# A decoder block on eight cores: the token mixer is planned one and a half FFNs ahead, on three residual sets

## The chip, the cores and the metric

The kernel runs on all 8 cores of one Trainium2 chip, two dies of four cores. Each core has five engines that run their own instruction streams: TensorE (PE) for matmuls, VectorE (DVE), ScalarE (ACT), GpSimd (POOL) and SyncE (SP), which here only issues DMAs. The cores don't talk to each other: each takes two of the sixteen sequences. The time is the device time of the slowest core, in microseconds.

## What is computed

One layer: a mixer (a convolution group and a gated linear attention group side by side) and a SwiGLU FFN, each with a residual. D is 1024, a sequence has 2048 tokens behind 16 meta tokens. The reference, cut:

```python
h = jnp.concatenate([meta, x], axis=1)
u = rms_norm(h, norm_mix_g[l]) @ w_in[l]
c_val, c_gate, q, k, v, g, gate_lr = jnp.split(u, split_idx, axis=-1)
y_conv = conv_group(c_val, c_gate, conv_w[l], ...)   # GLU, causal depthwise conv (31), LayerNorm, silu
y_gla = gla_group(q, k, v, g, gate_lr, ...)          # chunked linear attention, state carried along the sequence
h = h + jnp.concatenate([y_conv, y_gla], axis=-1) @ w_out[l]
h = h + swiglu(rms_norm(h, norm_ffn_g[l]), w_ffn_gate[l], w_ffn_up[l], w_ffn_down[l])
y = rms_norm(h, norm_final_g)
return y[:, N_META:]
```

## The kernel before

A core's 4096 tokens are cut into 8 blocks of 512 (T), each of four tiles of 128 tokens (NT). A block goes through `mixer` (L610) and then `ffn` (L1113). Its residual lies in SBUF as h[set][tile], and there are two sets: the mixer of block b+1 uses one while the FFN of block b uses the other.

**A mixer** is a list of units, each a Python function that adds instructions, with a cost. In order: load x into h (L629, on SP's queue) and take its row statistics; normalize and transpose four tiles into xT (bf16; by PE for blocks 0 and 1, by a DMA transpose on ACT's queue for the others, L599); four GLU units, which write vT and start 32 small copies vT to rep (L714) that lay the convolution's taps side by side; the gate's low-rank projection (`gate_z`, L660). This much is called the first half below. Then: values v_tm, convolution (L767), LayerNorm of its output and the decay scans, k and q, the attention's scores, states (S, Rbd on POOL, L983) and outputs (`o_tile`, L1015), output gates (`gate_tile`, L1000), and eight units of the output projection, which add to h; at the end each tile of h is normalized for the FFN and transposed into x2T. LayerNorm's mean and scale hold two of the three mtmp buffers until `ln_apply(3)` (L898) has run on POOL; the outputs' squares (ACT, L1033) need one as well. Block 0 also carries the meta tokens.

**An FFN** has 22 gate and up units of 16 matmuls each (L1126, counted at L605, the shared helper; tanh on ACT L1129, two products on DVE L1130 and L1132) and 12 down units (L1146, 176 matmuls). `final` then takes the row statistics of h, scales it (L1176) and stores it (L1179, on SP's queue); it stands at the end of the list, so it runs as the next FFN begins.

**Weights** are 48 tiles of 128 x 2048 in bf16. They come through two rings of four slots, one for the mixer, one for the FFN (block 0's v and g tiles also take the FFN ring). The first use of a tile reads it as float32 from wpack through POOL's queue (L427), which converts it, and SP stores the bf16 copy to scratch (L429); every later use reads the copy on SP's queue (L425). A slot is refilled when `wdone` is called for the tile in it.

**Order.** All operations are added to a planner. The plan is mixer 0 alone, then each FFN b merged with mixer b+1 by `merge` (L242), whose units lie between 10% and 85% of the FFN's cost (SPREAD). The place in the plan is an operation's rank. `schedule` (L143) then simulates all engines with modelled costs and gives each engine a fixed order: of the operations that are ready, the one of the lowest rank goes first. The order of an engine, and of its DMA queue, is fixed from then on; on the chip each instruction waits for its semaphores in that order. `mps` (L404) hands out PSUM banks 4 to 7 to mixers; banks 0 to 3 belong to the FFN.

Of the kernel before, what the change touches and what calls it, by code (L numbers as in the profile page):

```python
# [14 lines left out]
D = 1024  # L15
# [6 lines left out]
NT = 4  # L22
# [6 lines left out]
DMA_RATE, DMA_LAT = 380e3, 3.0  # L29
SPREAD = (0.1, 0.85)  # L30
# [6 lines left out]
class Buf:  # L37
    def __init__(self, name, psum=False):
        self.name = name
        self.lw = None  # L40
        self.rd = []
        self.psum = psum

# [16 lines left out]
class Meter:  # L60
# [7 lines left out]
    def __getattr__(self, name):  # L68
        def f(*args, **kw):
# [31 lines left out]
class Prog:  # L101
# [8 lines left out]
    def add(self, eng, fn, R=(), W=(), dkey=None):  # L110
# [32 lines left out]
    def schedule(self):  # L143
# [15 lines left out]
        while n < len(self.all):  # L159
# [17 lines left out]
            if o.dma:  # L177
                dma_free = max(dma_free, free[e]) + o.nbytes / DMA_RATE
                end = dma_free + DMA_LAT + (2.5 if o.dkey[0] == "h" else 0.0)
            else:  # L180
                end = free[e]
# [60 lines left out]
def merge(main, side, f0, f1):  # L242

    mt = sum(c for c, _ in main)
    st_ = sum(c for c, _ in side)
    out, done, i = [], 0.0, 0
    sdone = 0.0
    for c, fn in main:
        while i < len(side) and mt and done / mt >= f0 + (f1 - f0) * sdone / st_:
            out.append(side[i][1])  # L250
            sdone += side[i][0]
            i += 1
        out.append(fn)
        done += c
    out.extend(fn for _, fn in side[i:])
# [3 lines left out]
def build_program(nseq, seqlen):  # L259
# [9 lines left out]
    pre_d = din("pre", [128, D])  # L269
# [14 lines left out]
    with es:  # L284
# [3 lines left out]
        h = [[sb(f"h{s_}_{t}", [128, D]) for t in range(NT)] for s_ in range(2)]  # L288
# [28 lines left out]
        stb = sb("stb", [128, 6, NT])  # L317
# [36 lines left out]
        def build(wseq):  # L354

            P = Prog()
            Bh = [[Buf(f"h{s_}_{t}") for t in range(NT)] for s_ in range(2)]
            Bxn = [Buf(f"xn{i}") for i in range(3)]
            Bst = [Buf(f"st{i}") for i in range(2 * NT)]
            Bstb = [Buf(f"stb{t}") for t in range(NT)]  # L360
# [13 lines left out]
            Bcs = Buf("cs")  # L374
# [5 lines left out]
            Bvtm = [Buf(f"vtm{t}") for t in range(NT)]  # L380
            Bsg = [Buf(f"sg{i}") for i in range(2)]
            Blr = Bsg[0]
            Bsc = [Buf(f"sc{i}") for i in range(2)]
# [33 lines left out]
            order, stored, loaded = ([], []), set(), [0, 0]  # L417
# [23 lines left out]
            def wdone(r, k=1):  # L441
# [3 lines left out]
                for _ in range(k):  # L445
# [24 lines left out]
            gain(gmix, g_mix_d, "gm")  # L470
            P.add("sp", lambda e: e.dma_start(out=h[1][3][:], in_=pre_d), W=[Bh[1][3]], dkey="h1_3")
            for t in range(NT):
                P.add("sp", lambda e, t=t: e.dma_start(out=h[0][t][:], in_=xin[t * 128:(t + 1) * 128, :]),
                      W=[Bh[0][t]], dkey=f"h0_{t}")
# [829 lines left out]
```

How the kernel before makes its waits and increments, by code:

```python
    def emit(self, eng_name, eng, esem, dsem):  # L214
        seen = {}
        for b in self.ops[eng_name]:
            waits = {}
            for a in b.deps:
                if not self._needs_wait(a, b):
                    continue
                if a.dma:
                    s, v = dsem[a.dkey], (self.dcount[a.dkey] if a.dkey.startswith("const") else a.dval)
                else:
                    s, v = esem[a.eng], a.ticket
                k = id(s)
                if k not in waits or waits[k][1] < v:
                    waits[k] = (s, v)
            for k, (s, v) in waits.items():
                if seen.get(k, 0) >= v:
                    continue
                seen[k] = v
                eng.wait_ge(s, v)
            if b.fn is None:
                continue
            ins = b.fn(eng)
            if b.dma:
                ins.then_inc(dsem[b.dkey], 16)
            elif b.sig:
                ins.then_inc(esem[eng_name], 1)
```

## Time and profile before

| | |
|---|---|
| three runs shown, us | 1619.42, 1628.24, 1702.89 (median 1628.24) |
| the profiled execution, span of its slowest core, us | 1625.9 (all cores 1613.7 to 1625.9) |
| PE busy | 1473.5 us, 91% |
| DVE / ACT / POOL busy | 50% / 32% / 12% |
| mean granted clock of TensorE | 0.974 |
| DMA moved | 294.45 MB, 181 GB/s |
| mixer 0 alone, FFN 0, FFN 1, FFN 2 to 6 (each), FFN 7 and the end, us | 157.6, 194.4, 193.3, 189.9, 130.9 |

How to read the rows: L605 is line 605 of the kernel; `out<-in` names what an instruction writes and reads. A busy PE counts matmuls, whose ends are modelled; PEld is the loading of weights into the array, which overlaps it. The clock is the share of full speed that TensorE was granted: it is 1.0 or 0.5 at any time, 2.4 or 1.2 GHz, and the figure of a stretch is a mean. The DMA share is the mean busy share of the core's 16 DMA engines. "A <- B" means that A waited, and B's end released it. In the views by stage a row gives start:end, the length, the busy time (and instructions) of PE, PEld, DVE, ACT and POOL, then the clock, the DMA share and GB/s. SPq, ACTq and POOLq are the engines' queues at work on issuing DMAs.

### The profile page before, as it was taken

What the parts mean: (1) busy time and instruction counts of PE and PEld (TensorE: products, weight loads), DVE (VectorE), ACT (ScalarE), POOL (GpSimd) and SP (SyncE); (2) the same over time, 40 slices, a digit from 0 to 9 for tenths busy, and PEclk for the clock granted to TensorE, in tenths of its full rate; (3) what the DMA queues carried; (4) which work ended last, traced back from release to release, by engine and by line L of the source; (5) the groups of instructions that cost most, each with busy time, mean ns of one, the idle gap of its engine ahead of it and who ended that gap; (6) DMA issues with size and microseconds to landing.
All of it is one profiled execution on the core that took longest, in us unless ns stands there. A gap on an engine that the chain in (4) does not pass through costs nothing.

```text
span 1625.9 us, 26606 instructions; the slowest of 8 cores (1613.7 to 1625.9 us)
## 1 busy us (share of the span) xinstructions
PE 1473.5 (91%) x7992; PEld 676.4 (42%) x8066; DVE 810.4 (50%) x1833; ACT 513.8 (32%) x808; POOL 190.8 (12%) x221
## 2 busy tenths in 40 slices
PE   2766999988999979999999988999899999999995
PEld 2333444433444434443444433444344434444442
DVE  5256436644366542754437553566427544475523
ACT  3354243222342224413162222522244131622111
POOL 1050114100040001300040000400013000400000
PEclk9887999999999999999999999999999999999998
DMA  9991899988635875367653776437853676537651
GB/s 211 249 224 52 191 261 200 216 240 222 148 135 165 240 191 159 126 189 242 160 168 123 202 223 161 151 130 218 248 159 125 186 246 161 167 132 193 199 164 65
DMA packets 144171, 294.45 MB, mean 181 GB/s; under 512 B 63264, under 2 KB 80032, under 8 KB 144032
## 3 DMA queue, kind: packets, MB, share of 16 engines
q1 hardware_dynamic: 85008, 253.82, 48.9%
q0 software_dynamic: 7056, 25.23, 9.8%
q10 hardware_dynamic: 51968, 13.70, 5.8%
q8 instruction: 69, 1.13, 0.3%
q14 instruction: 70, 0.57, 0.1%
HBM read 245.70 MB, written 41.94 MB: 177 GB/s over the span
## 4 chain that ended last, share of the span: by engine, by line
PE 71%; DMA 12%; DVE 6%; issue 5%; ACT 2%; ACTq 2%; SPq 2%; POOL 1%; DVEq 0%; POOLq 0%
PE ps L605 48%; PE ps L1146 17%; DMA xT<-xn_tm 5%; DMA wring<-wsc 3%; PE ps L767 2%; DMA wsc<-wring 2%; SPq L714 1%; DVE xn_tm L581 1%; PE ps L674 1%; ACTq L599 1%; ACTq L714 1%; DMA h_2<-xin 1%; DMA gng<-gla_norm_g 1%; DMA wring<-wpack 1%; DVE ftmp L1130 1%
## 5 line engine op out<-in xcount | busy, mean ns | idle before, releaser
L605 PE MATMUL ps<-x2T,wring 128*128 128x512 bf16 x2816 | 639.5, 385 | 38.8 <-DMA wring<-wsc 20.1
L605 PEld LDWEIGHTS ps<-x2T,wring 128*128 128x128 bf16 x2816 | 273.4, 99 | 392.7 <-issue 85.1
L1146 PE MATMUL ps<-wring,actT 128*128 128x512 bf16 x1368 | 312.8, 380 | 5.4 <-DMA wring<-wpack 3.3
L1130 DVE SCALAR_TENSOR_TENSOR ftmp<-ftmp,ps 128x512 f32<-128x512 f32 x176 | 120.1, 685 | 209.2 <-ACT ftmp L1129 206.7
L1129 ACT ACTIVATE ftmp<-ps 128x512 f32<-128x512 f32 x176 | 103.9, 594 | 361.1 <-PE ps L605 255.2
L1146 PEld LDWEIGHTS ps<-wring,actT 128*128 128x128 bf16 x1408 | 136.8, 98 | 163.5 <-issue 5.7
L605 PE MATMUL ps<-xT,wring 128*128 128x512 bf16 x768 | 173.0, 381 | 19.5 <-DMA xT<-xn_tm 10.2
L983 POOL TENSOR_TENSOR Rbd<-S,emid 64x256 bf16<-64x256 f32 x64 | 45.2, 705 | 909.9 <-ACT emid L817 851.3
L1132 DVE SCALAR_TENSOR_TENSOR actT<-ftmp,ps 128x512 bf16<-128x512 f32 x176 | 119.3, 685 | 46.4 <-PE ps L605 39.4
L605 PEld LDWEIGHTS ps<-xT,wring 128*128 128x128 bf16 x768 | 74.5, 98 | 113.7 <-issue 27.7
L605 PE MATMUL ps<-wring,yT 128*128 128x512 bf16 x503 | 116.8, 380 | 1.7 <-DVE sto L551 0.9
L605 PE MATMUL ps<-wring,xT 128*128 128x512 bf16 x496 | 113.4, 379 | 1.6 <-issue 1.1
L605 PEld LDWEIGHTS ps<-wring,yT 128*128 128x128 bf16 x512 | 49.7, 98 | 59.7 <-issue 2.4
L707 DVE SCALAR_TENSOR_TENSOR vT<-mtmp,ps 128x512 bf16<-128x512 f32 x32 | 22.0, 688 | 105.3 <-issue 60.8
L605 PEld LDWEIGHTS ps<-wring,xT 128*128 128x128 bf16 x512 | 48.9, 98 | 58.3 <-issue 3.4
L767 PE MATMUL ps<-rep,wcv 128*32 128x512 bf16 x1024 | 58.4, 380 | 2.3 <-DMA rep<-vT 1.8
L1139 DVE TENSOR_TENSOR h_0<-h_0,ps 128x512 f32<-128x512 f32 x16 | 10.9, 684 | 97.2 <-PE ps L1146 97.2
L427 POOL DMA_DIRECT2D wring<-wpack x48 | 26.0, 544 | 223.4 <-PE ps L605 154.4
L697 ACT ACTIVATE mtmp<-ps 128x512 f32<-128x512 f32 (+1 forms) x36 | 20.1, 561 | 97.4 <-PE ps L605 87.3
L1169 ACT ACTIVATE xn_tm<-h_0 128x1024 bf16<-128x1024 f32 x8 | 8.5, 1058 | 128.1 <-DVE h_0 L1139 128.1
L902 POOL TENSOR_TENSOR rep<-rep,mtmp 128x512 f32<-128x512 f32 x32 | 41.0, 1282 | 26.1 <-ACT mtmp L792 22.9
L809 DVE TENSOR_TENSOR_SCAN csb<-ones,spb 128x128 f32<-128x128 f32 x64 | 27.2, 425 | 33.3 <-ACT spb L799 27.7
(191 smaller groups left out, 1260.6 us busy)
## 6 DMA issues: line engine op xcount, KB each, us to landing
wring<-wsc SPq DMA_DIRECT2D x336, 512.0 KB, 4.6
wring<-wpack POOLq DMA_DIRECT2D x48, 512.0 KB, 10.6
wsc<-wring SPq DMA_DIRECT2D x48, 512.0 KB, 10.2
rep<-vT SPq DMA_DIRECT2D x240, 67.5 KB, 2.8
h_0<-xin SPq DMA_DIRECT2D x8, 512.0 KB, 9.2
h_1<-xin SPq DMA_DIRECT2D x8, 512.0 KB, 10.2
h_2<-xin SPq DMA_DIRECT2D x8, 512.0 KB, 10.1
h_3<-xin SPq DMA_DIRECT2D x8, 512.0 KB, 10.9
```

What stands on the lines that cost most here:

```text
L427: P.add("pool", lambda e: e.dma_start(out=dst, in_=wpack[tile]), R=after, W=[B_], dkey=f"wp{sl}")
L605: ins = e.matmul(pt_ap, lhsT=lhs(kc), rhs=rhs(kc), start=(kc == 0), stop=(kc == KC - 1))
L707: P.add("dve", lambda e, pv=pv, th=th: e.scalar_tensor_tensor(out=vT[:, c, 32:32 + T], in0=th[:], scalar=1.0, in1=pv[:], op0=ALU.add, op1= ...
L714: P.add("act" if bi == 0 and g % 2 else "sp", lambda e, s_=s_, g=g, c0=c - 1: e.dma_start(out=rep[s_ * 32:(s_ + 1) * 32, c0:c0 + 2, g, :], ...
L767: ins = e.matmul(pcv[g * 32:(g + 1) * 32, :], lhsT=wcv[:, c, g, a, :], rhs=rep[:, c, g, 4 * a:4 * a + T], start=(a == 0), stop=(a == 7))
L809: P.add("dve", lambda e, i=i: e.tensor_tensor_scan(out=cs4[:, i, :], data0=ones[:], data1=sp4[:, i, :], initial=0.0, op0=ALU.mult, op1=ALU ...
L902: P.add("pool", lambda e: e.tensor_tensor(out=y, in0=y, in1=mu[:], op=ALU.subtract), R=[Bycv[c], Bmu], W=[Bycv[c]])
L983: P.add("pool", lambda e, t=t, hh=hh, rows=rows: e.tensor_tensor(out=Rbd[rows, t, :, hh, :], in0=S[rows, sl[t], :, :], in1=em2[rows, :, t] ...
L1129: P.add("act", lambda e: e.activation(out=th[:], in_=pg[:], func=AF.Tanh, scale=0.5), R=[Bpg], W=[Bth])
L1130: P.add("dve", lambda e: e.scalar_tensor_tensor(out=th[:], in0=th[:], scalar=1.0, in1=pg[:], op0=ALU.add, op1=ALU.mult), R=[Bpg, Bth], W=[ ...
L1132: P.add("dve", lambda e: e.scalar_tensor_tensor(out=actT[:, j, :], in0=th[:], scalar=0.5, in1=pu[:], op0=ALU.mult, op1=ALU.mult), R=[Bpu, ...
L1146: ins = e.matmul(ps[t][:], lhsT=actT[:, j, t * 128:(t + 1) * 128], rhs=wd3[:, j - j0, :], start=(j == 0), stop=(j == NJ - 1))
```

## The change

It gives the residual a third set and replans the order. A mixer is cut behind `gate_z`: its first half (PART1) lies between 64% and 96% of the FFN two blocks ahead, its second half (PART2) between 1% and 60% of the FFN one block ahead, and the norm for the FFN with its transposes (LATE) between 69% and 88% of that FFN. That norm takes the statistics of all four tiles, does one Newton iteration for the four together (`norm_all`) and then applies it tile by tile; before, each tile had its own. The four x loads of a block (LOAD) lie between 22% and 50% of the FFN two blocks ahead; the final statistics, scalings and stores of block b between 0.5% and 20% of FFN b+1. Both kinds of DMA go to POOL's queue, except the last block's stores. For mixer 0 the cut is behind q; what follows runs side by side with mixer 1's first half, which uses PSUM banks 0 to 3, the FFN's ftmp buffers and the FFN's weight ring; mixer 1's x is loaded beside mixer 0's earlier part and mixer 2's beside its later part.

To make room, tiles share memory: values in vT (in x2T for block 0), scores in spb (x2T), output gates and lrT in csb, y_tm in k_in, and mtmp has two buffers. At the start gmix is loaded behind the first x tile, the meta rows are 16 instead of 128, the first weight loads no longer wait for x, and the convolution's weights are built in four pieces. Waits of the convolution's copies are recorded more narrowly (A), a ring slot is refilled as soon as the tiles held before it are freed, and the planner's costs are new: a matmul 2.4 ns more, a DMA's latency 2.6 us, its occupation by kind.

```diff
--- before.py
+++ after.py
@@ -26,8 +26,9 @@
-DMA_RATE, DMA_LAT = 380e3, 3.0
-SPREAD = (0.1, 0.85)
+NH = 3
+PART2, LATE, PART1, LOAD = (0.01, 0.6), (0.69, 0.88), (0.64, 0.96), (0.22, 0.5)
+DMA_LAT = 2.6
...
-def merge(main, side, f0, f1):
...
+def spread(units, p0, p1):
+    total, done, out = sum(c for c, _ in units), 0.0, []
+    for c, fn in units:
+        out.append((p0 + (p1 - p0) * done / total, fn))
         done += c
...
-        h = [[sb(f"h{s_}_{t}", [128, D]) for t in range(NT)] for s_ in range(2)]
+        h = [[sb(f"h{s_}_{t}", [128, D]) for t in range(NT)] for s_ in range(NH)]
...
-        v_tm = sb("v_tm", [128, NT, 512], BF16)
-        sg = [sb(f"sg{i}", [128, 512]) for i in range(2)]
-        lrT = sg[0]
-        scb = [sb(f"scb{i}", [128, 2, 4, 128], BF16) for i in range(2)]
+        lrT = csb[:, 0, :]
...
-        y_tm = [sb(f"y_tm{i}", [128, 512], BF16) for i in range(2)]
+        y_tm = [k_in[:, i, :] for i in range(2)]
...
-        mtmp = [sb(f"mtmp{i}", [128, T]) for i in range(3)]
+        mtmp = [sb(f"mtmp{i}", [128, T]) for i in range(2)]
...
+            def early_ps():
+                i = nxt("eps", 4)
+                return ps[i], Bps[i]
...
             def build_wcv():
...
+                for c in range(4):
+                    P.add("dve", lambda e, c=c: e.tensor_tensor(
+                        out=wcv[:, c].rearrange("p g a n -> p (g a) n"),
...
+                if bi == 0:
+                    Bvtm = [Bx2T[t // 2] for t in range(NT)]
+                    Bsc = [Bx2T[2], Bx2T[3]]
+                else:
+                    Bvtm, Bsc = BvT, Bsp
...
-                    if load:
-                        for t in range(NT):
-                            P.add("sp", lambda e, t=t: e.dma_start(out=h[hs][t][:], in_=xin[row0 + t * 128:row0 + (t + 1) * 128, :]),
-                                  R=[Bact[2 * t + 1]] if bi > 1 else [Bvtm[t]], W=[Bh[hs][t]], dkey=f"h{hs}_{t}")
...
+                pbank = early_ps if bi == 1 else mps
+                tbuf = ftm if bi == 1 else mtm
...
-                            wt_g[c // 2] = wget(W_GATE + c // 2, W_VAL + c // 2)
+                            wt_g[c // 2] = wget(W_GATE + c // 2, W_VAL + c // 2, r=int(bi == 1))
...
+                cut = [len(units)]
...
+                def stats2():
+                    for t in range(NT):
+                        norm_stat(h[hs][t], Bh[hs][t], 1, t)
+                    stt["n2"] = norm_all(1)
+                late.append((0.6, stats2))
+                for t in range(NT):
+                    def apply2(t=t):
+                        i = norm_apply(h[hs][t], Bh[hs][t], gffn, stt["n2"], 1, t)
+                        transp(i, x2T[:, t], Bx2T[t], bi > 1)
+                    late.append((0.6, apply2))
+
+                def load(t):
+                    P.add("pool", lambda e: e.dma_start(out=h[hs][t][:], in_=xin[row0 + t * 128:row0 + (t + 1) * 128, :]),
+                          W=[Bh[hs][t]], dkey=f"p{hs}_{t}")
+                loads = [(1.0, lambda t=t: load(t)) for t in range(NT)] if bi else []
+                return units[:cut[0]], units[cut[0]:], late, loads
...
-                        P.add("sp", lambda e, t=t, ht=ht: e.dma_start(out=out[orow0 + t * 128:orow0 + (t + 1) * 128, :], in_=ht[:]),
-                              R=[Bht], dkey=f"h{hs}_{t}")
...
+                        P.add("pool" if not last else "sp", lambda e, t=t, ht=ht: e.dma_start(out=out[orow0 + t * 128:orow0 + (t + 1) * 128, :], in_=ht[:]),
+                              R=[Bht], dkey=f"h{hs}_{t}" if last else f"p{hs}_{t}")
...
+                final = [(1.0, stats)] + [(1.0, lambda t=t: finish(t, t + 1, fy[0][:, t:t + 1])) for t in range(NT)]
...
+            pre, post, late, _ = mix[0]
+            n = sum(c for c, _ in pre)
+            side(pre, 0.0, 1.0)
+            side(mix[1][3], 0.3, 0.7)
+            at += n
+            n = sum(c for c, _ in post + late)
+            side(post + late, 0.0, 1.0)
+            side(mix[1][0], 0.02, 0.98)
+            side(mix[2][3], 0.3, 0.9)
+            at += n
...
-                f = ffn(b % 2, blocks[b][0], b == nb - 1)
-                m = mix[b + 1] if b + 1 < nb else []
-                plan += merge(f, m, *SPREAD) if m else [fn for _, fn in f]
+                units, fin = ffn(b % NH, blocks[b][0], b == nb - 1)
+                n = sum(c for c, _ in units)
+                side(units, 0.0, 1.0)
+                side(final, 0.005, 0.2)
+                final = fin
+                if b + 1 < nb:
+                    side(mix[b + 1][1], *PART2)
+                    side(mix[b + 1][2], *LATE)
+                if b + 2 < nb:
+                    if b:
+                        side(mix[b + 2][3], *LOAD)
+                    side(mix[b + 2][0], *PART1)
+                at += n
```

## Rows read from the trace of the kernel before

**Rows 1.** Busy time by stage; engine counts in brackets, then clock, DMA share, GB/s

```profile
0.00:157.60 157.60, 88.17 (x623) 46.06 (x628) 79.57 (x208) 62.01 (x96) 32.81 (x49) 0.88 0.77 190
157.60:352.00 194.40, 185.58 (x1032) 85.92 (x1044) 91.76 (x206) 65.89 (x98) 36.33 (x50) 0.98 0.92 217
352.00:545.30 193.30, 182.92 (x969) 83.05 (x979) 96.71 (x217) 58.33 (x94) 20.01 (x20) 0.97 0.63 176
545.30:1495.00 949.70, 902.97 (x4847) 410.01 (x4891) 490.01 (x1097) 306.24 (x486) 101.63 (x102) 0.99 0.60 178
1495.00:1625.90 130.90, 113.89 (x524) 51.40 (x526) 52.37 (x108) 21.29 (x38) 0.00 (x0) 0.95 0.44 145
```

**Rows 2.** What PE waits for, 600 to 1450 us: total, times, longest

```profile
PE ps L605 <- DMA wring<-wsc: 13.5, 10, 3.0
PE ps L605 <- DMA xT<-xn_tm: 6.7, 4, 3.5
PE ps L605 <- DVE actT L1132: 6.3, 3, 5.4
...
PE ps L605 <- DVE ftmp L1130: 3.0, 5, 1.7
```

**Rows 3.** Order of time around 560 us: start, length, instruction, idle before

```profile
555.36 0.34 SPq L1179 DMA_DIRECT2D out<-h_0  x1
...
568.04 0.77 SPq L629 DMA_DIRECT2D h_3<-xin  x1
...
574.46 5.25 PE L605 MATMUL ps<-x2T,wring 128*128 128x512 bf16 x16 [2.59 <-DMA wring<-wsc]
```

**Rows 4.** SP's DMA queue on the page: packets, MB, share

```profile
q1 hardware_dynamic: 85008, 253.82, 48.9%
```

**Rows 5.** DMA issues on the page: count, KB each, us to landing

```profile
wring<-wsc SPq DMA_DIRECT2D x336, 512.0 KB, 4.6
...
rep<-vT SPq DMA_DIRECT2D x240, 67.5 KB, 2.8
...
h_0<-xin SPq DMA_DIRECT2D x8, 512.0 KB, 9.2
```

**Rows 6.** The chain that ended last, a first half's matmuls: start, length

```profile
415.55 13.97 PE ps L605 x64
...
429.52 0.55 PE ps L667 x8
...
431.90 1.72 PE ps L674 x4
```

**Rows 7.** Busy time by stretch (columns of rows 1), 100 to 160 us

```profile
120.00:140.00 20.00, 12.41 (x66) 6.36 (x68) 16.39 (x65) 5.09 (x8) 1.00 (x2) 0.73 0.00 1
...
sum 60.00, PE 31.33 PEld 16.64 DVE 43.93 ACT 28.08 POOL 17.02; mean PE 10.44 PEld 5.55 DVE 14.64 ACT 9.36 POOL 5.67
```

**Rows 8.** Costliest DVE groups of a block: busy, mean ns, idle before

```profile
L566 DVE SCALAR_TENSOR_TENSOR xn_tm<-h_3,stn,gffn 128x1024 bf16<-128x1024 f32 x1 | 1.3, 1285 | 0.5 <-DVE stn L540 0.5
...
L707 DVE SCALAR_TENSOR_TENSOR vT<-mtmp,ps 128x512 bf16<-128x512 f32 x4 | 2.8, 689 | 10.4 <-issue 7.1 <-PE ps L605 3.3
...
L538 DVE SCALAR_TENSOR_TENSOR stn<-stn 128x1 f32<-128x1 f32 x8 | 1.8, 219 | 0.8
```

**Rows 9.** DMA between 165 and 345 us: a queue, and its issues

```profile
q0 software_dynamic: 4314, 15.72, 55.3%
...
wring<-wpack POOLq DMA_DIRECT2D x30, 512.0 KB, 9.7
```

**Rows 10.** POOL's groups over the whole span: busy, mean ns, idle before

```profile
L983 POOL TENSOR_TENSOR Rbd<-S,emid 64x256 bf16<-64x256 f32 x64 | 45.2, 705 | 909.9 <-ACT emid L817 851.3 <-DVE S L977 50.2 <-PE ps L605 2.6
...
L902 POOL TENSOR_TENSOR rep<-rep,mtmp 128x512 f32<-128x512 f32 x32 | 41.0, 1282 | 26.1 <-ACT mtmp L792 22.9
...
L427 POOL DMA_DIRECT2D wring<-wpack x48 | 26.0, 544 | 223.4 <-PE ps L605 154.4 <-PE ps L1146 22.8 <-DMA wsc<-wring 17.0
```

**Rows 11.** What SP waits for, 540 to 800 us: total, times, longest

```profile
SPq L232 <- DVE h_0 L1176: 5.1, 2, 2.6
```

More of the change, by code:

```diff
@@ L42, in __init__ @@
         self.psum = psum
+class Held(list):
+    ring = 0
+    first = 0
 class Op:
@@ L123, in add @@
             for r in b.rd:
+                deps[id(r)] = r
+        for b in A:
+            for r in b.rd + ([b.lw] if b.lw is not None else []):
                 deps[id(r)] = r
@@ L373, in build @@
             Bsp = [Buf(f"sp{hp}") for hp in range(2)]
-            Bcs = Buf("cs")
+            Bcs = [Buf(f"cs{hp}") for hp in range(2)]
             Bmid = Buf("mid")
@@ L439, in wget, with wdone @@
                 return o
-            def wdone(r, k=1):
+            def wdone(o):
                 if wseq is None:
                     return
-                for _ in range(k):
+                r = o.ring
+                freed[r].update(range(o.first, o.first + len(o)))
+                while loaded[r] in freed[r]:
                     n = loaded[r]
@@ L474, in build @@
                       W=[Bh[0][t]], dkey=f"h0_{t}")
+                if t == 0:
+                    gain(gmix, g_mix_d, "gm")
+            if wseq is not None:
+                for n in range(2):
+                    wissue(0, n)
             cload(wgl[:], wglp_d, eng="pool")
             if wseq is not None:
-                for n in range(NWM):
-                    wissue(0, n, [Bh[0][0]] if n < 2 else [Bh[0][3]])
+                for n in range(2, NWM):
+                    wissue(0, n)
                 for n in range(NWF):
@@ L607, in mm8, with mixer, v_tm, scb @@
                 return f
-            def mixer(bi, row0, first, meta, load):
-                hs = bi % 2
-                units = []
+            def mixer(bi, row0, first, meta):
+                if bi == 0:
[3 more added lines that the diff above has]
+                    Bvtm, Bsc = BvT, Bsp
+                def v_tm(t):
+                    if bi == 0:
+                        return x2T[:, t // 2].rearrange("p k n -> p (k n)")[:, (t % 2) * 512:(t % 2) * 512 + 512]
+                    return vT[:, t, 32:32 + T]
+                def scb(pr):
+                    v = x2T[:, 2 + pr].rearrange("p k n -> p (k n)") if bi == 0 else spb[:, pr, :].bitcast(BF16)
+                    return v.rearrange("p (t a n) -> p t a n", t=2, a=4)
+                hs = bi % NH
+                units, late = [], []
                 s0 = (NT * bi) % (NT + 1)
@@ L634, in _ @@
                     if meta:
-                        xni["m"] = norm(h[1][3], Bh[1][3], gmix, 4)
+                        xni["m"] = norm(h[2][3], Bh[2][3], gmix, 4)
                     if bi == 0:
@@ L1212, in build @@
             P.rank = 1e9
-            P.add("pool", None, W=Bh[0] + Bh[1] + Bwsc)
+            P.add("pool", None, W=[b_ for s_ in Bh for b_ in s_] + Bwsc)
             return P, order
```

196 lines of the change are left out of this document (91 added, 105 removed).

## The prediction

> **What bounds the kernel now.** First the busy times by stage [rows 1], cut where the FFNs 0, 1, 2 and 7 begin. The reader is to see that TensorE (PE) works through nearly all of it, so that only the time in which it stands still or runs at half clock can be won. PE's column gives the price of a whole block: 902.97 us over the five FFNs 2 to 6, 180.6 each; their mean clock is 0.99, so some 1.5 of it is half speed, and I take 179 us of necessary PE work per block. Every stage then has a loss:
>
> - mixer 0 alone: 157.6 us with PE busy 88.17
> - FFN 0: 194.4 - 179 = 15.4; FFN 1: 193.3 - 179 = 14.3
> - FFN 2 to 6: 949.7 / 5 = 189.9, loss 10.9 each
> - FFN 7 alone with the end: 130.9, of which 113.9 is PE work
>
> Second, what PE waits for in 850 us of the steady part, about 4.5 blocks [rows 2]. Four entries make 29.5 us, 6.6 per block: weights from the scratch copy 3.0, the transposed input xT 1.5, DVE's actT and ftmp 2.1. The other 4.3 of the 10.9 are smaller waits, stretches at half clock that follow a stall, and gaps too small for that view. Third, the order of time at the start of an FFN [rows 3]: from 555.4 to 568.8 SP issues four output stores and four x loads among the weight reloads, and at 574.5 PE has waited 2.59 us for weights. On the whole execution SP's queue moves 253.82 MB in 48.9% of 1625.9 us [rows 4], 3.13 us per MB, so 1.64 us per 512 KB; eight such transfers are 13.1 us of all 16 DMA engines, put into 13.4 us. The x loads take 9.2 us to land where a weight tile's median is 4.6 [rows 5]. The mixer's norm, transposes and GLU stand behind those loads, hence the xT wait.
>
> **The change part by part.**
>
> *Mixer 1's first half moves beside mixer 0's second.* A first half costs PE a GLU of 64 matmuls, 13.97 us (0.218 each), and the gate, 1.72 and eight small ones, 0.55 [rows 6]: 16.2 us, taken as 16.5 with the gaps between them. It leaves FFN 0; in turn mixer 2's first half enters FFN 0, and so on to FFN 6, which keeps only a second half: 179 - 16.5 = 162.5. What does it cost in the first stage? From 100 to 160 PE is busy 31.3 of 60 us, DVE 43.9, ACT 28.1 [rows 7]. PE has room for all 16.5. DVE is fullest: it gains four applies at 1.285, four GLU products at 0.689 and one newton of nine small operations (0.2), 9.7 us; in the norm ahead of FFN 0 four newton columns of seven operations become one row of nine, 28 - 9 = 19 times 0.2, 3.8 less [rows 8]. Net 5.9, taken as wholly exposed: 157.6 + 6 = 163.6. Bounds: 0 (all in DVE's idle 16 us) and 16.5 (nothing overlaps). That the second norm now waits for all four residual tiles before it applies one is inside these bounds; in steady blocks it lies 12% of an FFN ahead of its use.
>
> *Weights.* Mixer 1's GLU tiles take the FFN ring: four reloads of 1.64 us, in a stretch in which DMA stands idle (its share is 0.00 from 120 to 140) [rows 7]. So only four FFN tiles fewer are waiting when FFN 0 begins. FFN 0 reads every FFN tile as float32: software queue 55.3% of 180 us for 30 tiles, 3.3 us each [rows 9], and 1.64 for the store of the copy: 4.9. That stage has a DMA share of 0.92 [rows 1]; I leave its loss at the 15.4 it has now, between 8 (mixer 1's waits go) and 30 (rival A).
>
> *x loads and output stores leave SP for POOL and are spread*: stores over 0.5 to 20% of an FFN, loads over 22 to 50%. SP is rid of eight issues per block; POOL gets them at some 0.54 us each, as for its weight loads [rows 10]: 4.4 us on top of 101.63 / 5 = 20.3 busy us per block [rows 1], hidden in its idle time. How soon a POOL-issued x load lands no row shows; it may be the 4.6 us of a weight tile or twice the 9.2 of today's x loads [rows 5]. Used at 64% of an FFN of some 184 us, a load issued by 50% has 25 us, so either costs nothing. Behind a POOL store that waits for DVE stand the LayerNorm multiplies and Rbd; nobody needs those in the first 20% of an FFN. The gain is in the burst: 6.6 us of stores now lie in some 37 us (20% of the FFN's 528 matmuls at 0.218, 23 us, and a third of the second half's 47), so a reload is held up by one transfer at most. Weights 3.0 -> 0.7; bounds 0 and 3.0.
>
> *A rule against this.* SP's queue is occupied [rows 3, 4], yet its longest wait for DVE's final scaling of tile 0 in 540 to 800 is 2.6 us, 5.1 in total [rows 11]: blocking in the queue is small. The Trainium skill ("Trainium Kernel Development and Optimization", Key Constraints) says that DMAs from SP, ACT and POOL run on the same 16 engines and that issuing from several only saves the sequencer's issue time. By that the change of queue is worth nothing on PE's path, and were it all that the change does to these transfers, the weights term would stay 3.0 and the sum be 6 x 2.3 = 14 more, 1590. The rows agree with the rule on the queue; what I count is the spreading.
>
> *The first half is half an FFN early.* x is there before its statistics are wanted, so ACT no longer stands behind a load with FFN tanhs waiting: actT and ftmp 2.1 -> 0.8. The chain apply, transpose, apply, transpose on two xn buffers stays and so does the GLU directly behind it: xT stays 1.5 (bounds 0 and 3). The convolution is now a half FFN behind its copies. The smaller waits inside the second half stay, the half clock after long stalls goes with the stalls: 4.3 -> 2, an estimate that keeps today's share of the whole, four tenths. Sum per block 0.7 + 1.5 + 0.8 + 2 = 5 us for FFN 1 to 6; bounds 2 (only the second half's own waits and a little) and 10.9 (nothing gone).
>
> *Shared memory, wcv in four pieces, gmix behind the first x tile, a meta load of 16 rows, the planner's new costs*: no operation of weight is added. Two mtmp buffers for three, gate buffers in csb, values in vT, scores in spb add waits; each reader in question ends in the second half (up to 60%) before the next first half (from 64%) writes. I count 0; the price if not is rival C.
>
> Sum: 163.6 + 6 x 179 + 162.5 + 130.9 + 15.4 + 6 x 5 = **1576 us**, against 1625.9 for the profiled execution (157.6 + 194.4 + 193.3 + 949.7 + 130.9). That one lies between the two lower of the three runs shown, so nothing is added. Gains: overlap 10.5, FFN 1 9, FFN 2 to 6 30.
>
> **The rivals.**
>
> A. *FFN 0 becomes DMA-bound.* Its down phase loads 12 float32 tiles (59 us of DMA), and now also four GLU tiles (6.6) and 32 convolution copies (2.2 MB, 6.8) [rows 5]: 72 us, against 38 of matmuls and 16.5 of the first half. For: share 0.92 already [rows 1]. Against: four ring slots can be filled ahead, 20 us. Price 15: 1591.
>
> B. *The waits only move.* The reloads still share the engines, the transposes still take their time, and the loss stays 10.9: 6 x 5.9 = 35 more, 1612. For: the same bytes move, and the steady DMA share is 0.60 [rows 1] with bursts. Against: the wait of [rows 3] lies behind the burst.
>
> C. *Slower: a square of the attention output waits on POOL.* With two mtmp buffers, the first o_tile square (ACT) waits until the last LayerNorm step on POOL lets mu go, behind Rbd 8 x 0.705, multiplies 8 x 1.28 and the loads 4 x 0.54, 18 us [rows 10]; behind it in ACT's order stand FFN tanhs, and PE is one bank pair (16 matmuls, 3.5 us) ahead. If that whole train is late, 14.5 us per block: 6 x 14.5 = 87, 1663. It decides from 8.3 us per block ((1626 - 1576) / 6). Against: no wait on POOL is among [rows 2], and before, with three buffers, the second square had the same wait.
>
> **How the numbers follow.** Forecast 0.52, A 0.17, B 0.18, C 0.13. The forecast's own bounds: 1545 (start 157.6, FFN 0 at 8, 2 per block) to 1596. The range reaches to B and leaves out C and a little at either end: 1545 to 1612. A measurement of this kernel tells 2% from no change: below 1595.7 is faster, above 1660.8 slower. Faster: 0.50 of the forecast, 0.11 of A, 0.02 of B, 0.63. Slower: most of C and a remainder, 0.12. Same: 0.25.
>
> **What would show it.** FFN 0 begins near 164; PE busy above 45 of the 60 us before it. FFN 1 to 5 take some 184 us each with no run of stores and loads in their first 20 us, and waits on weights fall below 1 us per block. FFN 6 takes some 167. Wrong if FFN 0 takes over 205 (A), if the four entries of [rows 2] still make over 6 us per block (B), or if ACT's L1033 or POOL appears among PE's releasers (C).

## The result, and the profile after

Over 20 executions of each, the changed kernel takes 1624.78 us (median, 1605.79 at the lowest) and the kernel before 1630.54 (1619.42 at the lowest). The ratio is 0.9944, with an interval from 0.9916 to 0.9972: about half a per cent faster, less than the 2% that counts as a difference here. The forecast was 1576, in a range from 1545 to 1612. The time lies above the range.

The profiled execution has a span of 1633.3 us on its slowest core, 1602.9 on its fastest, and is one of the longer of the 20; in before these were 1625.9 and 1613.7. First the view by stage, cut where FFN 0, 1, 2, 6 and 7 begin (columns as in [rows 1]):

```profile
0.00:185.00 185.00, 119.40 (x760) 61.16 (x761) 89.52 (x220) 75.31 (x115) 38.52 (x58) 0.91 0.78 194
185.00:408.80 223.80, 190.96 (x1020) 86.69 (x1019) 89.69 (x188) 61.89 (x97) 37.67 (x52) 0.94 0.98 192
408.80:588.80 180.00, 175.28 (x955) 79.70 (x956) 94.97 (x197) 59.57 (x96) 24.95 (x27) 0.99 0.66 193
588.80:1336.50 747.70, 724.12 (x3913) 329.12 (x3912) 387.35 (x801) 243.84 (x389) 95.61 (x113) 0.98 0.62 182
1336.50:1498.40 161.90, 160.86 (x896) 74.00 (x895) 82.17 (x175) 48.43 (x79) 21.61 (x23) 1.00 0.54 159
1498.40:1633.30 134.90, 114.08 (x529) 51.52 (x527) 52.85 (x108) 21.53 (x38) 2.19 (x4) 0.93 0.41 141
```

The reader is to see that the time did move, in both directions. FFN 1 to 6 take 180.0 + 747.7 + 161.9 = 1089.6 us, where before took 193.3 + 949.7 = 1143.0 [rows 1]: 53.4 less. The start takes 185.0 instead of 157.6, FFN 0 takes 223.8 instead of 194.4, and the last stage 134.9 instead of 130.9: 60.8 more. Some of both is work that was moved (mixer 1's first half into the start, the one in FFN 6 away), but the start and FFN 0 cost far more than that.

The cores differ much here, so what follows goes by means over the cores. Each row is one profiled execution of one kernel; the starts of the FFNs are the first gate matmuls on x2T in each core's trace, and the last column counts from the start of the last matmul. The experiments are told below.

| kernel | FFN 0 begins | FFN 0 | FFN 1 | FFN 2 to 5, each | FFN 6 | after the last matmul |
|---|---|---|---|---|---|---|
| before | 161.6 | 192.4 | 188.5 | 189.1 | 189.3 | 16.7 |
| after | 183.9 | 214.8 | 180.9 | 185.4 | 160.9 | 21.2 |
| e1, x loads held | 193.0 | 214.9 | 180.1 | 185.1 | 160.6 | 21.2 |
| e2, weights wait for x (cores 0 to 3) | 172.9 | 212.1 | 180.4 | 182.3 | 160.7 | 21.2 |
| e3, TensorE transposes | 182.8 | 190.6 | 180.5 | 184.6 | 160.6 | 21.2 |
| e4, hold at chunk 18 | 182.1 | 221.8 | 180.6 | 188.5 | 160.6 | 21.2 |
| e5, e2 and e3 together | 174.2 | 189.9 | 179.9 | 182.2 | 160.6 | 21.2 |
| e6, e5 with SP's queue | 181.5 | 189.2 | 176.3 | 180.0 | 160.6 | 16.6 |
| e7, e5 with a hold at chunk 7 | 171.6 | 189.0 | 173.8 | 178.7 | 160.6 | 21.2 |
| e8, e5 without the overlap | 195.9 | 200.0 | 180.3 | 185.1 | 160.6 | 21.2 |
| e9, e7 with SP's queue | 172.3 | 191.0 | 174.1 | 178.8 | 160.6 | 17.2 |
| e10, the hold at chunk 7 alone | 182.6 | 213.3 | 174.5 | 179.1 | 160.7 | 21.2 |
| e11, transposes issued by SP | 182.1 | 199.4 | 180.0 | 185.2 | 160.6 | 21.2 |

In some executions the cores of a die ran at a lower granted clock: the ratios, and the medians given with the experiments, leave these out, and e2's row is that of cores 0 to 3, since its cores 4 to 7 ran so.

What after loses is no accident of its one execution. The kernels that leave a stretch as it is show the same there: FFN 0 begins at 182 to 183 in e3, e4, e10 and e11, takes 212 to 222 in e1, e2, e4 and e10, and FFN 2 to 5 take 184.6 to 185.2 in e1, e3 and e11.

Three stretches of the order of time in after show where the three losses are. The first is the start, core 2 (start, length, engine, line, what it does, idle before and releaser):

```profile
1.58 1.22 POOL L425 DMA_DIRECT2D wring<-wpack  x2 [0.88 <-POOLq L264]
3.30 1.09 POOL L425 DMA_DIRECT2D wring<-wpack  x2
6.03 3.70 POOL L1139 DMA_DIRECT2D h<-xin  x7
6.46 0.70 SPq L458 DMA_DIRECT2D gng<-gla_norm_g  x1
...
34.30 0.17 DVE L518 TENSOR_SCALAR gb<-gb 128x2 f32<-128x2 f32 x1 [7.09 <-DMA gng<-gla_norm_g]
```

Four float32 weight loads go out at 1.6 to 4.4 us, beside mixer 0's x and before the constants. Seven of the eight x loads of mixers 1 and 2 follow at 6.0, though the plan ranks them at 30% and later: the planner starts what is ready, and a rank only orders what is ready at the same time. The last constant, asked for at 6.46, is what VectorE waits for until 34.3.

The second is FFN 0, core 6:

```profile
250.00 18.57 ACTq L607 DMA_TRANSPOSE xT<-xn_tm  x1
...
268.67 0.60 ACT L1161 ACTIVATE ftmp<-ps 128x512 f32<-128x512 f32 x1 [18.09 <-issue]
...
270.21 5.01 PE L613 MATMUL ps<-x2T,wring 128*128 128x512 bf16 x16 [10.80 <-DVE ftmp L1162]
...
285.63 1.28 DVE L589 SCALAR_TENSOR_TENSOR xn_tm<-h,stb,gmix 128x1024 bf16<-128x1024 f32 x1 [7.33 <-DMA xT<-xn_tm]
...
288.17 0.59 PE L1077 MATMUL ps<-ident,k_in 128*128 128x128 bf16 x4 [8.96 <-DVE sto L555]
```

Issuing one DMA transpose for mixer 2 keeps ScalarE's queue for 18.57 us, a tanh stands behind it, and TensorE waits 10.8. Later VectorE stands at the apply for the next tile, which waits for that transpose to land, with the work that TensorE needs behind it: 8.96.

The third is FFN 3, core 6:

```profile
799.19 0.53 POOL L1139 DMA_DIRECT2D h<-xin  x1 [1.26 <-DMA out<-h]
...
803.84 1.06 ACT L581 ACTIVATE xn_tm<-h 128x1024 bf16<-128x1024 f32 x1 [7.51 <-DMA h<-xin]
...
813.50 0.69 ACT L795 ACTIVATE rep<-ps,cvec 128x512 bf16<-128x512 f32 x1
...
814.34 1.86 PE L805 MATMUL ps<-rep,ones_bf 128*128 128x512 bf16 x4 [4.50 <-ACT rep L795]
```

The four stores go out from 786.2 and the four x loads from 794.4 to 799.7, each as its buffer's store has landed. ScalarE then stands 7.51 us at the first norm statistic, because x has not landed; the convolution's square behind it is late, and TensorE waits 4.5. This is what TensorE waits for between 600 and 1450 us (total, times, longest), to set beside [rows 2]:

```profile
PE ps L805 <- ACT rep L795: 18.6, 4, 4.9
PE ps L1178 <- DMA wring<-wsc: 4.6, 4, 1.6
```

The waits for xT, actT and ftmp are gone, those for weights are down from 13.5 to 4.6, and a new one has come: 4.7 us in each of FFN 2 to 5.

### The profile page after: what moved, and what is told of

The parts are those of the page before. It is cut to its first block, busy times and chain, and to the rows that moved or that the text cites. A ratio compares the mean times of both kernels' runs of the same rounds, so it can differ in the third digit from the quotient of the medians.

```text
span 1633.3 us, 26086 instructions; the slowest of 8 cores (1602.9 to 1633.3 us)
## 1 busy us (share of the span) xinstructions
PE 1484.7 (91%) x8066; PEld 682.2 (42%) x8066; DVE 796.6 (49%) x1685; ACT 510.6 (31%) x808; POOL 220.5 (14%) x277
## 4 chain that ended last, share of the span: by engine, by line
PE 69%; DMA 17%; issue 4%; DVE 3%; ACT 3%; SPq 3%; ACTq 1%; POOL 0%; DVEq 0%; POOLq 0%
PE ps L613 50%; PE ps L1178 13%; DMA h<-xin 4%; DMA wring<-wpack 3%; DMA out<-h 2%; DMA xT<-xn_tm 2%; DMA wring<-wsc 2%; SPq L735 2%; DMA gng<-gla_norm_g 2%; DMA wsc<-wring 1%; PE ps L789 1%; ACTq L735 1%; PE ps L695 1%; PE ps L805 1%; DVE h L1211 1%
## 5 line engine op out<-in xcount | busy, mean ns | idle before, releaser
L613 PE MATMUL ps<-x2T,wring 128*128 128x512 bf16 x2816 | 641.1, 382 | 13.8 <-DVE ftmp L1162 12.9
L1178 PE MATMUL ps<-wring,actT 128*128 128x512 bf16 x1408 | 317.8, 382 | 14.6 <-DMA wring<-wsc 6.8
L613 PE MATMUL ps<-xT,wring 128*128 128x512 bf16 x768 | 179.7, 386 | 6.3 <-ACT mtmp L718 4.8
L613 PE MATMUL ps<-wring,xT 128*128 128x512 bf16 x512 | 123.3, 389 | 0.1
L581 ACT ACTIVATE xn_tm<-h 128x1024 bf16<-128x1024 f32 x60 | 63.4, 1057 | 162.6 <-DVE h L1122 107.6
L1122 DVE TENSOR_TENSOR h<-h,ps 128x512 f32<-128x512 f32 x64 | 43.9, 686 | 44.4 <-PE ps L613 42.5
L1008 POOL TENSOR_TENSOR Rbd<-S,emid 64x256 bf16<-64x256 f32 x64 | 41.1, 643 | 180.9 <-DVE S L1002 98.6
L1202 ACT ACTIVATE xn_tm<-h 128x1024 bf16<-128x1024 f32 x32 | 33.4, 1045 | 102.4 <-DVE h L1171 62.5
L1171 DVE TENSOR_TENSOR h<-h,ps 128x512 f32<-128x512 f32 x64 | 39.7, 682 | 51.8 <-PE ps L1178 51.6
## 6 DMA issues: line engine op xcount, KB each, us to landing
h<-xin POOLq DMA_DIRECT2D x28, 512.0 KB, 11.6
```

Of the source, the lines that this page charges most:

```text
L581: P.add("act", lambda e: e.activation(out=xn_tm[i][:], in_=ht[:], func=AF.Square, accum_out=stb[w][:, 0, slot:slot + 1]), R=[Bht], W=[Bxn[ ...
L613: ins = e.matmul(pt_ap, lhsT=lhs(kc), rhs=rhs(kc), start=(kc == 0), stop=(kc == KC - 1))
L1008: P.add("pool", lambda e, t=t, hh=hh, rows=rows: e.tensor_tensor(out=Rbd[rows, t, :, hh, :], in0=S[rows, sl[t], :, :], in1=em2[rows, :, t] ...
L1122: P.add("dve", lambda e: e.tensor_tensor(out=hh_, in0=hh_, in1=pt[:], op=ALU.add), R=[Bpt, Bh[hs][t]], W=[Bh[hs][t]])
L1171: P.add("dve", lambda e: e.tensor_tensor(out=hh_, in0=hh_, in1=ps[t][:], op=ALU.add), R=[Bps[t], Bh[hs][t]], W=[Bh[hs][t]])
L1178: ins = e.matmul(ps[t][:], lhsT=actT[:, j, t * 128:(t + 1) * 128], rhs=wd3[:, j - j0, :], start=(j == 0), stop=(j == NJ - 1))
```

## The experiments

The theory: the planner pulls work forward that nothing holds back any more, in three places, and the overlap itself is worth what was put on it. Against it stand, in turn: that other loads or the overlap are at fault at the start; that FFN 0 is bound by its DMAs' bytes (the prediction's rival A); that the steady waits are a matter of the queue.

**e1: the x loads held.** A makes an operation wait for all that has read or written a tile so far; Bx2T stands for mixer 0's values, Bsto for its attention outputs, Bact[j] for chunk j of the running FFN.

```diff
-                          W=[Bh[hs][t]], dkey=f"p{hs}_{t}")
+                          W=[Bh[hs][t]], dkey=f"p{hs}_{t}",
+                          A=([Bx2T[t // 2]] if bi == 1 else [Bsto[t % 2]] if bi == 2 else ()))
-            side(mix[1][3], 0.3, 0.7)
+            side(mix[1][3], 0.5, 0.7)
-            side(mix[2][3], 0.3, 0.9)
+            side(mix[2][3], 0.45, 0.9)
```

> The changed kernel with one thing put back: the x loads of mixer 1 wait until mixer 0 has made its v tiles, and those of mixer 2 until mixer 0's o tiles, instead of going out in the first 10 us. If early x loads are what delays the start (my theory), the constants land near 12 us and not at 28, and FFN 0 starts at 168 to 175 on the mean of the cores (183.9 in the changed kernel, 161.6 before). If the weight loads that no longer wait for x are the cause, FFN 0 starts at 182 or later here, and the next run shows the gain. If the overlap of the two mixers itself costs the time, neither moves it by more than 3 us.

FFN 0 begins at 193.0, 9 us later than in after, and on core 2 the last constant is there at 37.5, where after has 34.3. The theory falls for the x loads. Holding them has a price of its own: GpSimd issues in the order that the planner has fixed. Its waits on core 2 up to 200 us:

```profile
POOL wring L425 <- DMA h<-xin: 15.6, 1, 15.6
POOL h L1139 <- ACT x2T L775: 15.0, 1, 15.0
```

The second row is the hold; behind it stood weight loads of the first stage. That this makes up the whole 9 us was not shown.

**e2: the weights wait for x.**

```diff
                 for n in range(2):
-                    wissue(0, n)
+                    wissue(0, n, [Bh[0][0]])
...
                 for n in range(2, NWM):
-                    wissue(0, n)
+                    wissue(0, n, [Bh[0][3]])
```

> The changed kernel with one other thing put back: the first weight loads of ring 0 wait for mixer 0's x, as before. If the early x loads of mixers 1 and 2 are the cause of the late start (my theory), FFN 0 starts within 3 us of 183.9; if the weight loads are, it starts at 168 to 175.

FFN 0 begins at 172.9, 11.0 us sooner. On core 2:

```profile
8.53 1.08 POOL L425 DMA_DIRECT2D wring<-wpack  x2
15.49 3.18 POOL L425 DMA_DIRECT2D wring<-wpack  x6 [5.88 <-DMA h<-xin]
25.60 0.17 DVE L518 TENSOR_SCALAR gb<-gb 128x2 f32<-128x2 f32 x1 [2.30 <-DMA gng<-gla_norm_g]
```

The constants are there at 25.6 instead of 34.3, though the x loads of mixers 1 and 2 still go out early. Busy time in the first 100 us of core 2, after and then e2:

```profile
0.00:100.00 100.00, 49.95 (x260) 26.02 (x263) 37.31 (x93) 33.20 (x56) 13.14 (x31) 0.93 0.95 234
```

```profile
0.00:100.00 100.00, 59.78 (x408) 29.93 (x412) 39.88 (x98) 39.18 (x65) 18.00 (x34) 0.93 0.95 249
```

TensorE has done 9.8 us more of its work by then. The weight loads are the cause of half of the late start (11.0 of the 22.3 us between before and after).

**e3: TensorE transposes for mixer 2.**

```diff
-                        transp(xni[t], xT[:, t], BxT[t], bi > 1)
+                        transp(xni[t], xT[:, t], BxT[t], bi > 2)
```

> The changed kernel, but TensorE and not the DMA transposes mixer 2's normalized x, in FFN 0. If FFN 0 is long because ScalarE's queue stands at a DMA transpose (18.57 us) and the tanhs behind it are late (my theory), FFN 0 falls from a mean of 214.8 us to 195 to 203, and the tanh waits of 10.80 and 8.96 us are gone. If FFN 0 is bound by the bytes that its DMAs move (rival), it stays within 5 us of 214.8, and the waits are for weights instead.

FFN 0 falls to 190.6, below what it was in before, with a DMA share still at 0.95. What TensorE waits for in that stage, core 6 of after (185 to 409 us) and of e3 (183 to 375):

```profile
PE ps L613 <- DVE ftmp L1162: 12.9, 2, 10.8
PE ps L1077 <- DVE sto L555: 9.0, 1, 9.0
PE ps L1178 <- DMA wring<-wpack: 6.7, 3, 3.9
```

```profile
PE ps L1178 <- DMA wring<-wpack: 2.5, 4, 0.8
PE ps L613 <- DMA wring<-wpack: 2.0, 2, 1.2
```

**e11: the same transposes, issued by SP.** e3 also takes the transposes' bytes from the DMA engines. This kernel leaves them there and changes the queue alone.

```diff
-                        transp(xni[t], xT[:, t], BxT[t], bi > 1)
+                        transp(xni[t], xT[:, t], BxT[t], bi > 1, "sp" if bi == 2 else "act")
```

`transp` issues on the engine that it is given.

> The changed kernel with mixer 2's four DMA transposes issued on SP's queue instead of ScalarE's; the same bytes move in the same stage. If FFN 0 is long because ScalarE's queue stands at a transpose with tanhs behind it (my theory), FFN 0 falls from 214.8 us towards 195 to 205, unless SP, standing there in its turn, holds back reloads of weights: then the waits are for wring. If what costs is the transposes' share of the busy DMA engines (rival), FFN 0 stays at 210 to 220, and the tanh waits of 10.80 and 8.96 us stay as well.

FFN 0 takes 199.4, 12.7 below the lowest of the five kernels that leave the transposes on ScalarE's queue (212.1 to 221.8): 15.4 of e3's 24.2 us come with the queue alone, with all the bytes still there, at a DMA share of 0.97. What the other 8.8 are was not shown. TensorE's waits on core 6 (183 to 400 us), to set beside the 12.9 and 9.0 of after:

```profile
PE ps L1178 <- DMA wring<-wpack: 7.9, 3, 4.0
PE ps L613 <- DVE ftmp L1162: 4.3, 2, 2.4
PE ps L1077 <- DVE sto L555: 1.5, 1, 1.5
```

The cores of after point the same way. The longest transpose issue on core 1, where core 6 has 18.57 us:

```profile
249.36 7.78 ACTq L607 DMA_TRANSPOSE xT<-xn_tm  x1
```

Core 1's FFN 0 took 201.5 us and core 6's 223.8, with 10.8 us between the two issues. The three cores with a longest issue of 7.8 to 13.0 us took 201.5 to 211.9, the five with 17.4 to 18.7 took 217.5 to 223.8. In e10 the order is looser (core 2: 10.7 and 229.9). So rival A's sign (over 205) came, and most of the loss was not the bytes.

**e4: a hold at chunk 18 in the steady FFNs.**

```diff
-                            norm_stat(h[hs][t], Bh[hs][t], 0, t)
+                            norm_stat(h[hs][t], Bh[hs][t], 0, t, [Bact[18 + t // 2]] if bi > 1 else ())
```

`norm_stat` passes the last argument on as A. The x loads of mixers 3 to 7 got A=[Bact[6 + 2 * t]].

> The changed kernel, with the x loads of mixers 3 to 7 held apart (each waits for a chunk of the running FFN, the 6th, 8th, 10th and 12th) and the norm statistics of mixers 2 to 7 held until the 18th and 19th chunk. If the burst of x loads right behind the stores makes ScalarE's statistics wait and the convolution's square behind them late (my theory), TensorE's 18.6 us of waits for rep between 560 and 1500 fall below 6, and FFN 2 to 5 fall from 185.4 to 180 to 182.5. If the FFNs are as long as their TensorE work makes them (rival), they stay within 1.5 us of 185.4.

A miss: FFN 2 to 5 rise to 188.5. TensorE's waits between 600 and 1450 on core 6:

```profile
PE ps L613 <- DMA xT<-xn_tm: 19.3, 4, 6.2
PE ps L1178 <- DMA wring<-wsc: 10.1, 5, 2.8
PE ps L1178 <- DVE h L1171: 5.5, 3, 2.7
```

The wait for the square is gone, as expected. But now the statistics are so late that the transposes are, and TensorE waits for xT, as before the change. So place matters: after x has landed, early enough for the transposes.

The hold also tells something of FFN 0, which this run was not made for. It moves mixer 2's transposes from 243 to 297 us in after to 299 to 350, near their place in the plan. Their longest issue still takes 12.1 to 18.3 us, by core, and FFN 0 lasts 221.8. So it is not their coming early that costs there.

**e5: e2 and e3 together.**

> The changed kernel with the two findings together: the first weight loads of ring 0 wait for x as before the change, and TensorE transposes for mixer 2. If the two costs lie in different stretches and add (my theory), the means by stage are those of the two kernels apart: FFN 0 starts at 171 to 175 us and lasts 188 to 193, FFN 1 to 5 last 180 to 185, and the time is 1570 to 1590 us, 0.963 to 0.975 of the kernel before. If the weight loads that wait push their traffic into FFN 0 (rival), FFN 0 grows by what the start gains, and the time stays at 1595 to 1605.

The means of the stages are those of the two apart, 174.2 and 189.9, and the time is 1588.45 us (median), 0.9748 of before (0.9677 to 0.9818), at the upper edge of what was expected; the interval reaches past 0.98, so the 2% are not certain. FFN 2 to 5 also fell, from 185.4 to 182.2, with no edit to them. e2 alone has 182.3 there and e3 184.6, so this came with the edit to the weights; what in the new order does it was not settled.

**e6: loads and stores back on SP's queue.** In e5, `P.add("pool", ...)` at L1139 and L1214 becomes `P.add("sp", ...)`.

> As the kernel with both findings, but the x loads of mixers 1 to 7 and the output stores of FFN 0 to 6 go back from GpSimd's queue to SP's. If which queue issues them matters only through GpSimd's closing drain (my theory), the stages stay within 1.5 us each and the stretch after the last matmul falls from 21.2 to 17: 3 to 6 us less in all. If the move to GpSimd is what lets the weights come in time (rival), each FFN from 1 to 5 grows by 1.5 us or more, with waits for wring, and the time grows by over 8 us.

The time is 1574.54 us (median), the ratio 0.9648 (0.9588 to 0.9708). It is neither theory cleanly. After the last matmul 4.6 us are gone, as expected. FFN 1 to 5 take 2 to 4 us less each. x lands sooner, after 9.3 us from SP and 10.3 from GpSimd (means of the cores' medians, 600 to 1450), and TensorE's waits at L805 on core 2 fall from 18.4 to 5.2 us (560 to 1430); that the landing alone does this was not shown. And FFN 0 begins 7.3 us later. SP's queue at the start, core 2:

```profile
8.40 0.61 SPq L458 DMA_DIRECT2D gng<-gla_norm_g  x1
9.06 7.20 SPq L1139 DMA_DIRECT2D h<-xin  x4
...
18.18 8.91 SPq L1139 DMA_DIRECT2D h<-xin  x4
27.18 1.09 SPq L427 DMA_DIRECT2D wsc<-wring  x2
```

SP is at the eight x loads until 27, instead of GpSimd; which of the transfers behind them costs the time was not traced. (e9, below, leaves these eight on GpSimd and begins FFN 0 at 172.3.) TensorE had 50.58 us of work behind it at 100 us, against 56.91 in e5.

**e7: a hold at chunk 7.** As e5, and in `norm_stat` A=[Bact[7 + t]] for mixers 3 to 7; the loads are free.

> As the kernel with both findings, with the norm statistics of mixers 3 to 7 held until the chunks 7 to 10 of the running FFN are done, so that x has landed when ScalarE comes to them, and early enough for the transposes. If a late x load ahead of the convolution's square makes TensorE wait (my theory), waits for rep and for xT are both under 1 us per FFN, and FFN 2 to 5 last 179.5 to 182. If any hold only moves the wait, as the hold at chunk 18 did (rival), FFN 2 to 5 last 183 to 188, with the wait on xT or on wring.

FFN 2 to 5 take 178.7 us, the 179 of TensorE work that the prediction had counted, and all that TensorE waits for from 600 to 1450 on the slowest core is one line:

```profile
PE ps L1178 <- DMA wring<-wsc: 1.6, 2, 1.2
```

The ratio is 0.9529 (0.9486 to 0.9572), a median of 1554.48 us.

**e10: the hold alone**, on the changed kernel.

> The changed kernel with the hold at chunks 7 to 10 alone; the weights do not wait for x and the DMA transposes for mixer 2. If the three costs are independent (my theory), FFN 1 to 5 fall to 174 to 180 each, some 30 us less in all, the start stays at 181 to 185 and FFN 0 at 210 to 220; the time is 1585 to 1600. If the steady FFNs gained only because FFN 0 was mended (rival), FFN 2 to 5 stay at 184 to 186.

FFN 2 to 5 take 179.1 and FFN 1 174.5, while the start (182.6) and FFN 0 (213.3) stay: the loss in the steady FFNs does not hang on the other two. The ratio is 0.9813 (0.9736 to 0.9890), so that alone the hold is not certain to bring 2%.

**e8: the overlap undone.** As e5, with A=ByTg on mixer 1's statistics, and its first half planned behind mixer 0's second.

> As the kernel with both findings, with the overlap of mixers 0 and 1 undone: mixer 1's statistics, and so its first half, wait until mixer 0 has its y tiles. If the overlap is worth what the prediction put on it (10.5 us, my theory), FFN 0 starts 8 to 14 us later than in that kernel, with every other stage within 3 us. If the two mixers only stand in each other's way (rival), it starts within 3 us of it or sooner.

FFN 0 begins at 195.9, 21.7 us later than in e5, and takes 10 us more. The overlap is worth twice what was put on it. FFN 2 to 5 are back at 185.1, where e5 has 182.2; that, too, is not explained.

**e9: the best.** As e7, with L1214 and the x loads of mixers 3 to 7 on SP's queue.

> The kernel with both findings and the hold at chunks 7 to 10, with the output stores and the x loads of mixers 3 to 7 back on SP's queue; the x loads of mixers 1 and 2 stay on GpSimd's, so that the first weights and constants do not stand behind them. If the queue costs only through the drain and the landing of x, and the hold has already covered the late landing (my theory), the stretch after the last matmul falls from 21.2 to 17, FFN 0 starts within 4 us of 171.6, FFN 2 to 5 stay at 178.5 to 179.5: 4 to 5 us less than with the hold alone, 1545 to 1555. If stores on SP's queue hold back the weight loads behind them (rival), FFN 2 to 5 rise to 180 or more with waits for wring, and nothing is gained.

1549.97 us median, a ratio of 0.9533 (0.9489 to 0.9577). The stretch after the last matmul is 4 us shorter, FFN 2 to 5 stay at 178.8; FFN 0 begins 0.7 later and takes 2.0 more, so that against e7 nothing is settled. SP now issues stores and loads in a burst:

```profile
728.74 0.34 SPq L1214 DMA_DIRECT2D out<-h  x1
729.23 0.32 SPq L423 DMA_DIRECT2D wring<-wsc  x1
729.93 3.91 SPq L1214 DMA_DIRECT2D out<-h  x3
733.94 0.77 SPq L1139 DMA_DIRECT2D h<-xin  x1
734.86 0.99 SPq L423 DMA_DIRECT2D wring<-wsc  x2
738.36 3.75 SPq L1139 DMA_DIRECT2D h<-xin  x3
```

These are eight transfers in 13.4 us, just as in [rows 3], and yet TensorE waits 1.5 us for weights in the 850 us from 600.

## Why the prediction was wrong, point by point

On the mean of the cores after takes 1617.1 us, 40.7 more than the sum of the forecast: 20.3 at the start, 20.4 in FFN 0 and 4.0 at the end, less 4.1 in FFN 1 to 6. Three steps failed: a term that was left out (2), the loss kept for FFN 0 (3), and the statistics that were to come after x (4). One term was half of what it measured (1).

| term | predicted | after, core 6 | with its loss mended (mean) |
|---|---|---|---|
| start | 163.6 | 185.0 | 174.2 (e5) |
| FFN 0 | 194.4 | 223.8 | 190.6 (e3) |
| FFN 1 | 184 | 180.0 | 174.5 (e10) |
| FFN 2 to 5, each | 184 | 186.9 | 179.1 (e10) |
| FFN 6 | 167.5 | 161.9 | 160.6 (e5) |
| FFN 7 and the end | 130.9 | 134.9 | 130.9 (e9: 113.7 + 17.2) |

1. **"Mixer 1's first half moves beside mixer 0's second", +6.** The mechanism was right and the size was not: with the weight loads mended the start grows by 12.6 us (161.6 to 174.2, e5), not 6. Both parts of the term were too small. e8 begins FFN 0 at 195.9 and before at 161.6: without the overlap a first half adds up to 34 us there, not 16.5, and the overlap hides 21.7 of it, not 10.5. TensorE's busy time shows part of the gap. From 100 us to FFN 0 core 2 has 34.59 in before and 59.03 in e5, 24.4 more, of which 2.2 are work that before had done by 100 us: that sum had left out the 32 transposes that TensorE does for mixer 1, and priced matmuls at full clock, where the clock of that stretch is 0.86. The bound "16.5 (nothing overlaps)" was no bound, since it was TensorE's time and not the chain's.
2. **What was not costed at all: that "the first weight loads no longer wait for x".** This step failed. The section on the change tells of it; the prediction has no term for it, and it costs 11.0 us (e2). The step to make was on the queue: what does each transfer that is let go early stand in front of? Here x and the constants.
3. **FFN 0, "I leave its loss at the 15.4 it has now", 8 to 30.** This step failed. On the mean of the cores the loss is 214.8 - 179 = 35.8, outside the bounds. The bounds were for DMA bytes and waits of mixer 1. The prediction moves mixer 2's first half into this stage and prices its weight tiles and copies, but not its four transposes on ScalarE's queue, which had been in FFN 1 at a DMA share of 0.63. Their issue, shortest, median and longest in ns, in before (core 4, FFN 1) and in after (core 6, FFN 0):

```profile
L599 ACTq DMA_TRANSPOSE xT<-xn_tm x4: 1248/2418/3538, 396.6 to 407.2; - x4
```

```profile
L607 ACTq DMA_TRANSPOSE xT<-xn_tm x4: 1247/1446/18567, 246.6 to 292.3; - x4
```

With TensorE doing them the loss is 11.6 (e3), inside. The bytes that rival A counts, weights and copies, all still move in e3; the bytes of the transposes can be at most the 8.8 us that e11 leaves.
4. **"x is there before its statistics are wanted, so ACT no longer stands behind a load".** This step failed. The plan's percentages were read as times. But a load goes when its buffer's store has landed, and a statistic is placed when the planner's model has x there, and the model gives it 2.6 us of latency and some 1.5 of occupation, where the median measured is 11.6. The loads came earlier than planned (18 us into FFN 3, a tenth of it), and the statistics with them. So ScalarE stood at x. The term, actT and ftmp 0.8, came out at nothing; in its place TensorE waited 4.7 us for rep in each of FFN 2 to 5. Without that one wait they take 6.3 us less (e10).
5. **"What I count is the spreading": weights 3.0 -> 0.7.** The size came true (4.6 us in 4.6 blocks, 1.0 each), the reason did not. Nothing was spread: stores and loads still go in 13.5 us in after, and in e9, where SP issues them as before, the weights wait is 0.3 a block. What removed it is open; narrower waits and earlier refills of ring slots came with the change and were not tried apart.
6. **"The change of queue is worth nothing on PE's path", by the rule that the prediction names.** In the steady FFNs, once the hold is there, that holds: 178.7 on GpSimd's queue, 178.8 on SP's. The rule of the Trainium skill ("Trainium Kernel Development and Optimization", Key Constraints), that another issuing engine only saves issue time, agrees with this pair. Where the order in a queue decides, the choice did matter here: 7.3 us at the start, x landing 1.0 us apart, and 4.5 at the end, next.
7. **FFN 7 and the end, kept at 130.9.** It is 4 us longer, a term put at nothing: GpSimd's last instruction in the trace, a drain, takes 8.631 us in after and 4.062 in before.
8. **"xT stays 1.5"; shared memory 0; rival C.** xT's wait is gone altogether, memory cost nothing that shows, and no wait on POOL's release of mtmp appears among TensorE's (POOL is named there for mtmp with 0.4 us, for a product that it made). FFN 6 is better than forecast by 5.6.

FFN 1 to 6 together were forecast at 1087.5 and took 1083.4 on the mean, by errors that cancel (points 4, 5 and 8). The miss is the start and FFN 0: 163.6 + 194.4 = 358.0 forecast, 398.7 measured on the mean, 408.8 on the slowest core.

## What to carry to other kernels

When a change takes away a dependency, list what it had been holding back, and ask for each operation let loose which queue it now enters and what stands behind it: here that was worth 11 us at the start and 6 in each of FFN 1 to 5. Ask the same of work that moves to another stage: four transposes, issued in 3.54 us at most beside a DMA share of 0.63, cost 24 us beside one of 0.98. Together that is far more than the half per cent that the change brought. A place in a plan is no time: an operation comes when its inputs are ready by the model, and where the model's load takes a third of the measured one, an engine is put in front of data that is not there. Hold such work by a dependency on the stage in which it belongs, and look at both sides of it, as e4 and e7 do with the same hold eleven chunks apart.

## What the runs showed of the hardware

- Issuing a DMA transpose kept ScalarE's queue for 1.25 to 2.87 us in FFN 3 of after (core 6). In FFN 0, where the DMA share was 0.98, the longest of four took 7.8 to 18.7, by core, and the shortest 1.2 to 1.6; on SP's queue in e11 the longest took 4.4 to 10.0. The Trainium skill ("Perfetto Trace Analysis", What "DMA-bound" means) reads such a window on an engine's track as descriptor generation and not data movement; here the same instruction's window ran from 1.25 to 18.57 us on one core within one stage, so its length in an idle stretch is no price for a busy one, and what fills the long windows no run shows.
- GpSimd's closing drain grows with the DMAs that GpSimd has issued: 4.062 us after 49, 4.711 after 57 (e9) and 8.631 after 105, some 0.08 us for each.
- In after the cores' spans lie 30.4 us apart, in before 12.2, with the same program on each. Most of the spread is FFN 0's, 201.5 to 223.8: the time of the slowest core rests on the stage in which the DMA engines are full.
